# The eight residual half tiles of a unit moved behind its last output chunk, three slots apart

## The chip, the cores and the metric

The kernel runs on the 8 cores of one Trainium2 chip, the same program on every core with other data. No core talks to another. The metric is the device time of the slowest core, in microseconds; the time before is the median of three runs. The profile shows one execution, on its slowest core (core 6).

## The reference

Two decoder layers over `x` (4 sequences of 2048 tokens, 2048 wide). Each layer is, cut to what matters:

```
h    = rms_norm(x, pre_w)
proj = h @ w_in                       # 2048 x 6016 columns
ya, yb, yc, yd = four token mixers    # delta-rule state (RWKV-7), banded attention,
                                      # causal pooling, spatial gating
y    = concat(ya, yb, yc, yd) * silu(gate)
out  = x + rms_norm(y @ w_out, post_w)
```

The last line is what the change touches: the output projection, its post-norm and the addition of the residual `x`.

## The kernel before, in words

**Tiling.** Each core has half a sequence to deliver, 1024 tokens, and computes over blocks of 512 tokens. A unit is one block in one layer; `UNITS` lists eight as (layer, block, full). Six are full (0, 1, 3, 5, 6, 7), two are light (2 and 4: they only bring the recurrent state up to date). In a full unit, TensorE multiplies the block with the projection weights in chunks. A chunk is one 128 x 512 result in one of the two PSUM banks `dense`, made by 16 matmuls of 128 x 512; four chunks of a group (GA, GB, GC, Q, C, GD, VD, U) share one 2 MB weight tile in `wbuf`, of which there are two.

**The output projection of a unit is done one full unit later.** In the chunk list of unit n the 16 output chunks O0,0 to O3,3 of the full unit before stand between the A groups and GA. `Om,i` is column block m (512 wide) of token tile i (128 tokens). VectorE multiplies it with the post-norm weight into a bf16 tile (L984, into `obuf`, which is the `hT` buffer of the next unit and shows as `sb_hT`), and ScalarE squares it for the norm (L827, into `sb_aob`). After unit 7 its own 16 output chunks stand alone at the end of the program. So there are six places with output chunks: in units 1, 3, 5, 6 and 7, and at the end.

**The residual step `fo`** (u, i, h), eight per full unit: tile i of four, half h of two (1024 columns). For h = 0, VectorE first adds up the four sums of squares (L1162, L1164, L1166, one element per partition each), GpSimd takes the power -0.5 (L1321), then for both halves VectorE does `xr = obuf * scale + xr` over 128 x 1024 (L1169). The residual is in `xr`, which has two halves, one per h. It is loaded by SyncE's queue.

**SyncE's order.** At O3,0 it issues the loads of halves (0,0) and (0,1) (L1411). In `sp_fo` it waits for VectorE's result, issues the store of that half (L1418), and then the load of the half after it, for which it waits for the earlier store of the same buffer:

```
q.wait_ge(v_out, ("fo", u, i, h))
e.dma_start(out=(out_d if l else x1_d)[...], in_=xr[:, h, :])
m = 2 * i + h + 1
if 2 <= m < 8:
    res_load(q, u, m)
```

So a load is issued once the `fo` before it is done, not earlier, and the loads come one at a time. The same queue issues the 2 MB weight loads (L1336), each when a group's last chunk is done, for the group after the next.

**What sets the order.** `schedule()` gives every chunk two slots, one for each half of its 16 matmuls, and puts all other steps at slots. All five engines walk through the one list `SCHED` in that order, each doing its own part of each step. Nothing is reordered at run time: an engine that waits in one step does none of the later ones. In the slots around the change stand the chunk steps `ck`, and the recurrence: its preparation `pp`, the products `rp` (L1022 on VectorE), the solve steps `rs` (L1033 on VectorE, L564 on TensorE) and the state steps `rw`, `ru`, `rh` (L1038, L1047, L1052). A gate chunk (GA to GD) goes through ScalarE (L798) and VectorE (L978). The chunk step of the next unit's C group and its `pw` step wait for the last `fo`; they stand 32 slots behind O3,3.

**Early on** GpSimd's queue also carries 34 conversions of weights from float32 to bf16 in DRAM (L1180, `wsc_in`, `wsc_out`); the last are issued in unit 1's GA and GB groups.

Of the kernel before, what the change touches and what calls it, by code (L numbers as in the profile page):

```python
# [207 lines left out]
def schedule():  # L208
    pos, base = {}, {}
    t = 0  # L210
    for k, (n, u, g, c) in enumerate(CHUNKS):
        base.setdefault(n, t)
        pos[u, g, c] = t + 1
        t += 2
    at = {}

    def put(s, *item):
        at.setdefault(max(int(s), -1), []).append(item)

    busy = 0  # L220
    for u, (l, b, full) in enumerate(UNITS):
        b0 = base[u]
        late = u > 0 and not UNITS[u - 1][2]
        n0, ns = (b0 - 22, 5) if late else (b0 - 30, 6)
        if u == 0:
            n0, ns = -1, 0
        for i in range(4):
            put(n0 + ns * i, "na", u, i)
            put(n0 + ns * i + 2 if u else -1, "nb", u, i)
            for h in range(2):  # L230
                put(n0 + ns * i + 4 + h if u else -1, "nt", u, i, h)
        put(pos[u, "X", 0] + 2, "lo", u)
        ends = []
        for p in range(4):
            s = max(pos[u, "A%d" % p, 2] + 1, busy)
            busy = s + (5 if late else 6)
            for k in range(4):
                put(s + (0, 1, 3, 4)[k], "pp", u, p, k)
            ends.append(s + 4)
        r0 = ends[-1] + 2  # L240
        dp = 13
        for d in range(4):
            s = r0 + dp * d
            for j in range(4):
                put(s + j, "rp", u, d, j)
            for st in range(1, 7):
                put(s + 3 + st, "rs", u, d, st)
            for k in range(2):
                put(s + 10 + 3 * k, "rw", u, 2 * d + k)
                put(s + 11 + 3 * k, "ru", u, 2 * d + k)  # L250
                put(s + 12 + 3 * k, "rh", u, 2 * d + k)
        rend = r0 + dp * 3 + 15
        busy = rend + 1
        if not full:
            continue
        for g in range(4):
            put(pos[u, "C", g] + 1, "pw", u, g)
            put(pos[u, "C", g] + 4, "pm", u, g)
        gs = max(rend + 2, pos[u, "C", 3] + 6)
        for p in range(4):  # L260
            for k in range(4):
                put(gs + 3 * p + k, "gn", u, p, k)
        for i in range(4):
            t = pos[u, "Q", 3] + 2 + 6 * i
            for cc in range(2):
                put(t + cc, "as", u, i, cc)
                put(t + 2 + cc, "av", u, i, cc)
            put(t + 5, "ao", u, i)
        put(pos[u, "Q", 3] + 2 + 18 + 6, "ac", u)
        for i in range(4):  # L270
            put(pos[u, "VD", i] + 1, "sv", u, i)
            put(pos[u, "VD", i] + 2, "sw", u, i)
        for g in range(4):
            put(pos[u, "U", g] + (0 if (u, g) == (NU - 1, 3) else 2), "sg", u, g)
        for i in range(4):
            for h in range(2):
                put(pos[u, "O3", i] + 1 + h, "fo", u, i, h)
    seq = list(at.pop(-1, []))
    for k, (n, u, g, c) in enumerate(CHUNKS):
        for h in range(2):  # L280
            seq.append(("ck", n, u, g, c, h))
            seq += at.pop(2 * k + h, [])
    for s in sorted(at):
        seq += at[s]
    return seq


SCHED = schedule()
NR = 3

# [1215 lines left out]
```

## Time and profile before

| | |
|---|---|
| median of 3 runs | 2832.4 us (2829.76 to 2833.37) |
| the profiled execution, its own time | 2824.2 us |
| its span on the slowest core (6) | 2822.6 us |
| spans of the 8 cores | 2794.3 to 2822.6 us |
| mean granted TensorE clock by core | 0.885 to 0.892 of full speed |
| busy: TensorE, VectorE, ScalarE, GpSimd | 1963.8, 1175.4, 973.9, 412.2 us |

The span is the time from the first to the last instruction of a core. No engine is busy all the time, so the time is set by chains of waits between them. A row of waits says how long an engine stood idle directly before an instruction and what ended that; since the engines work in order, everything behind that instruction on the engine stood too. A row of windows gives the busy time of each engine in a stretch. The profiled execution is 8.2 us below the median.

### The profile page before, as it was taken

To read this page: it belongs to the slowest core of one execution; us is meant where nothing else is said; L and a number is where in the kernel's file an instruction comes from. 1 tells how busy PE (TensorE), PEld (TensorE's weight loads), DVE (VectorE), ACT (ScalarE), POOL (GpSimd) and SP (SyncE) were. 2 spreads that over 40 slices of the span, in tenths; PEclk is the share of its full clock that TensorE was granted. 3 is DMA by queue.
4 is the path that set the end of the run, shared out by engine and by line. 5 is a ranking of instruction groups with operands and counts; after the bars stand their busy time and mean duration, and the time that the engine had idled before them with its cause. 6 is when DMAs were issued, how large, how long until landed. Compare 5 with 4: busy or idle time off the path is not lost.

```text
span 2822.6 us, 55631 instructions; the slowest of 8 cores (2794.3 to 2822.6 us)
## 1 busy us (share of the span) xinstructions
PE 1963.8 (70%) x21868; PEld 992.8 (35%) x22208; DVE 1175.4 (42%) x1934; ACT 973.9 (35%) x1639; POOL 412.2 (15%) x681
## 2 busy tenths in 40 slices
PE   0246657655538777966886688499785978777883
PEld 0112324312224333432453344145343434344431
DVE  0124235423223455444564544357453444544342
ACT  0223224332112555225445522435441344422330
POOL 1011021220000221001211200221220022200210
PEclk9978879877769999989997799799897999998997
DMA  9799988997875343252323234432235332333324
GB/s 153 116 153 162 156 155 158 157 163 125 171 156 140 150 155 129 103 191 97 121 95 143 83 114 151 128 149 88 90 135 157 114 142 101 123 132 143 124 101 153
DMA packets 45184, 379.33 MB, mean 134 GB/s; under 512 B 5120, under 2 KB 5376, under 8 KB 22016
## 3 DMA queue, kind: packets, MB, share of 16 engines
q1 hardware_dynamic: 39600, 308.91, 33.0%
q0 software_dynamic: 5328, 66.85, 18.8%
q8 instruction: 181, 2.97, 0.4%
q14 instruction: 75, 0.61, 0.1%
HBM read 417.42 MB, written 91.23 MB: 180 GB/s over the span
## 4 chain that ended last, share of the span: by engine, by line
PE 41%; DMA 27%; DVE 10%; issue 10%; ACT 9%; POOL 2%; another core or an unknown queue 1%; SPq 1%; DVEq 0%; ACTq 0%; POOLq 0%
PE dense L544 21%; PE dense L539 8%; DMA sb_xr<-x 7%; DMA sb_wbuf<-wsc_in 6%; PE solve L564 6%; DMA sb_xt<-x 4%; DMA sb_pw<-post_norm_w 4%; DMA sb_xr<-x_scratch 2%; PE comm L564 2%; DMA wsc_in<-w_in_p 2%; DVE sb_xr L1169 2%; DVE sb_PR L1022 1%; PE dense L541 1%; ACT sb_xn L750 1%; ACT sb_xn L760 1%
## 5 line engine op out<-in xcount | busy, mean ns | idle before, releaser
L544 PE MATMUL dense<-sb_hT,sb_wbuf 128*128 128x512 bf16 (+2 forms) x4246 | 1058.0, 397 | 179.3 <-DMA sb_wbuf<-wsc_in 88.2
L544 PEld LDWEIGHTS dense<-sb_hT,sb_wbuf 128*128 128x128 bf16 x4464 | 421.4, 103 | 658.5 <-issue 280.1
L539 PE MATMUL dense<-sb_wbuf,sb_yT 128*128 128x512 bf16 x1447 | 368.0, 403 | 59.9 <-ACT sb_aob L827 21.5
L539 PEld LDWEIGHTS dense<-sb_wbuf,sb_yT 128*128 128x128 bf16 x1536 | 144.6, 102 | 219.9 <-issue 82.1
L827 ACT ACTIVATE sb_aob<-dense 128x512 bf16<-128x512 f32 x96 | 57.2, 596 | 406.5 <-DVE sb_hT L984 406.5
L1022 DVE TENSOR_TENSOR sb_PR<-solve,sb_cb 128x512 bf16<-128x512 f32 x256 | 163.5, 681 | 35.3 <-PE solve L564 34.6
L1033 DVE TENSOR_TENSOR sb_TT<-solve,sb_TT 128x512 bf16<-128x512 f32 x160 | 110.0, 687 | 156.6 <-PE solve L564 156.5
L1266 POOL TENSOR_TENSOR sb_Hf<-sb_hs,sb_sC 128x256 f32<-128x256 f32 x64 | 43.4, 677 | 809.6 <-DVE sb_hs L1047 809.6
L1169 DVE SCALAR_TENSOR_TENSOR sb_xr<-sb_hT,sb_sm,sb_xr 128x1024 f32<-128x1024 bf16 x48 | 61.6, 1283 | 239.1 <-DMA sb_xr<-x 172.8
L504 PE MATMUL comm<-sb_cb,sb_xn 128*128 128x128 bf16 x512 | 49.4, 254 | 160.2 <-ACT sb_xn L760 131.1
L564 PE MATMUL solve<-sb_PR 64*64 64x64 bf16 x4608 | 106.6, 197 | 56.5 <-DVE sb_TT L1025 39.3
L984 DVE TENSOR_TENSOR sb_hT<-dense,sb_pw 128x512 bf16<-128x512 f32 x96 | 66.1, 689 | 186.3 <-PE dense L539 119.3
L974 DVE SCALAR_TENSOR_TENSOR sb_rk<-dense,sb_pcol,sb_shb 128x512 f32<-128x512 f32 x56 | 42.0, 750 | 235.7 <-ACT sb_shb L796 233.7
L978 DVE SCALAR_TENSOR_TENSOR sb_yT<-sb_shb,dense 128x512 bf16<-128x512 f32 x96 | 65.9, 687 | 175.4 <-ACT sb_shb L798 175.1
L871 ACT CAST sb_PR<-solve 128x512 bf16<-128x512 f32 x128 | 74.8, 584 | 165.6 <-PE solve L564 165.4
L564 PEld LDWEIGHTS solve<-sb_PR 64*64 64x64 bf16 x4608 | 92.4, 113 | 72.3 <-issue 72.1
L796 ACT ACTIVATE sb_shb<-dense,sb_pcol 128x512 f32<-128x512 f32 x96 | 64.9, 683 | 151.1 <-PE dense L544 149.8
L798 ACT ACTIVATE sb_shb<-dense 128x512 f32<-128x512 f32 x96 | 56.5, 596 | 164.0 <-PE dense L544 163.8
L564 PE MATMUL comm<-sb_PR 64*64 64x64 bf16 x1408 | 72.2, 200 | 57.0 <-DVE sb_Hb L1052 44.1
L750 ACT ACTIVATE sb_xn<-sb_xt 128x1024 bf16<-128x1024 f32 x64 | 67.0, 1052 | 129.5 <-DMA sb_xt<-x 122.1
L872 ACT CAST sb_PR<-solve 128x512 bf16<-128x512 f32 x160 | 94.7, 592 | 24.1 <-PE solve L564 23.9
L541 PE MATMUL dense<-sb_wbuf,sb_hT 128*128 128x512 bf16 x358 | 98.5, 418 | 5.4 <-issue 4.4
(168 smaller groups left out, 2970.8 us busy)
## 6 DMA issues: line engine op xcount, KB each, us to landing
sb_wbuf<-wsc_in SPq DMA_DIRECT2D x49, 2048.0 KB, 8.1
sb_wbuf<-wsc_in SPq DMA_DIRECT2D x40, 1536.0 KB, 6.7
sb_wbuf<-wsc_out SPq DMA_DIRECT2D x24, 2048.0 KB, 7.9
wsc_in<-w_in_p POOLq DMA_DIRECT2D x16, 2048.0 KB, 33.1
sb_xt<-x SPq DMA_DIRECT2D x16, 1024.0 KB, 6.0
wsc_out<-w_out_p POOLq DMA_DIRECT2D x8, 2048.0 KB, 36.6
sb_xr<-x SPq DMA_DIRECT2D x32, 512.0 KB, 7.1
x_scratch<-sb_xr SPq DMA_DIRECT2D x32, 512.0 KB, 3.6
```

The source lines that it names most:

```text
L539: mm = e.matmul(P[:, :], lhsT=yT[:, k, c * 128:(c + 1) * 128], rhs=wt[:, k, :], start=s_, stop=t_)
L541: mm = e.matmul(P[:, :], lhsT=hh[:, k, c * 128:(c + 1) * 128], rhs=wt[:, k, :], start=s_, stop=t_)
L544: mm = e.matmul(P[:, 0:m], lhsT=wt[:, k, c * 128:(c + 1) * 128], rhs=hh[:, k, 512 - m:512], start=s_, stop=t_)
L564: mm = e.matmul(P[h_, cols], lhsT=lf(h_), rhs=rf(h_), start=start, stop=stop, skip_group_check=True)
L750: e.activation(out=xn[:, sl], in_=xt[:, sl], func=AF.Square, scale=D ** -0.5, accum_out=sm[:, o0 + h:o0 + h + 1])\
L871: e.copy(out=PR[:, :, 0:64], in_=tiles(SB[1][:, :], 8)).then_inc(*a_rw.hit(("LT", u, d, st)))
L872: e.copy(out=PR[:, :, 384:448], in_=tiles(SB[2][:, :], 8)).then_inc(*a_rw.hit(("L", u, d, st)))
L978: e.scalar_tensor_tensor(out=yT[:, GATES[g] + c, :], in0=ringbuf(u, g, c)[:, 0:512], scalar=1.0, in1=P[:, :], op0=ALU.add, op1=ALU.mult)\
L984: e.tensor_tensor(out=obuf(n)[:, c, m * 512:(m + 1) * 512], in0=P[:, :], in1=pw[:, m % 2, :], op=ALU.mult).then_inc(*v_ck.hit(key))
L1022: e.tensor_tensor(out=PR[:, (j // 2) * 4 + p, :], in0=SB[m % 3][:, :], in1=C_("mask"), op=ALU.mult).then_inc(*v_rw.hit(("rp", u, d, m)))
L1033: e.tensor_tensor(out=TT[:, :, :], in0=tiles(SB[0][:, :], 8), in1=TT[:, :, :], op=ALU.add).then_inc(*v_rw.hit(("TT", u, d, st)))
L1169: e.scalar_tensor_tensor(out=xr[:, h, :], in0=obuf(n)[:, i, h * 1024:(h + 1) * 1024], scalar=sm[:, 59:60], in1=xr[:, h, :], op0=ALU.mult, ...
```

## The change

One line of `schedule()`:

```diff
         for i in range(4):
             for h in range(2):
-                put(pos[u, "O3", i] + 1 + h, "fo", u, i, h)
+                put(pos[u, "O3", 3] + 1 + 3 * (2 * i + h), "fo", u, i, h)
```

`pos` is one more than a chunk's first slot. Before, `fo` (i, 0) and (i, 1) stand behind the first and the second half of the chunk that follows O3,i: two per chunk, in O3,1, O3,2, O3,3 and GA0. Now the first stands behind the first half of the chunk after O3,3, and each of the others three slots (one and a half chunks) behind the one before; the eighth is 21 slots behind the first, in GC2. At the end of the program no chunk follows O3,3, so all eight come after it. TensorE's and ScalarE's instructions stay in their order; VectorE's, GpSimd's and SyncE's move.

SyncE in unit 7, whose stretch has the output chunks of unit 6 (`wbuf` is a weight load, `xr<-` a residual load, `out<-` a store). Before:

```order
L1336 DMA sb_wbuf<-wsc_in 128x8192
L1411 DMA sb_xr<-x_scratch 128x1024 x2
L1418 DMA out<-sb_xr 128x1024 x2
L1411 DMA sb_xr<-x_scratch 128x1024
L1418 DMA out<-sb_xr 128x1024
L1411 DMA sb_xr<-x_scratch 128x1024
L1418 DMA out<-sb_xr 128x1024
L1411 DMA sb_xr<-x_scratch 128x1024
L1418 DMA out<-sb_xr 128x1024
L1411 DMA sb_xr<-x_scratch 128x1024
L1336 DMA sb_wbuf<-wsc_in 128x8192
L1418 DMA out<-sb_xr 128x1024
```

and now:

```order
L1336 DMA sb_wbuf<-wsc_in 128x8192
L1411 DMA sb_xr<-x_scratch 128x1024 x2
L1336 DMA sb_wbuf<-wsc_in 128x8192
L1418 DMA out<-sb_xr 128x1024 x2
L1411 DMA sb_xr<-x_scratch 128x1024
L1418 DMA out<-sb_xr 128x1024
L1411 DMA sb_xr<-x_scratch 128x1024
L1336 DMA sb_wbuf<-wsc_in 128x8192
L1418 DMA out<-sb_xr 128x1024
L1411 DMA sb_xr<-x_scratch 128x1024
L1418 DMA out<-sb_xr 128x1024
L1411 DMA sb_xr<-x_scratch 128x1024
```

The first row is GA's weights. GB's stood between the sixth and the seventh half and now stand in front of the first store; GC's (the eighth row) and, further on, Q's now stand between the residual's transfers too.

VectorE at the same place. Before, from O3,0's chunk on:

```order
L984 TENSOR_TENSOR sb_hT<-dense,sb_pw 128x512
L1033 TENSOR_TENSOR sb_TT<-solve,sb_TT 128x512
L1162 TENSOR_SCALAR sb_sm<-sb_ssq 128x1
L1164 TENSOR_TENSOR sb_sm<-sb_ssq 128x1
L1166 TENSOR_TENSOR sb_sm<-sb_sm 128x1
L1169 SCALAR_TENSOR_TENSOR sb_xr<-sb_hT,sb_sm,sb_xr 128x1024
L1033 TENSOR_TENSOR sb_TT<-solve,sb_TT 128x512
L984 TENSOR_TENSOR sb_hT<-dense,sb_pw 128x512
L1169 SCALAR_TENSOR_TENSOR sb_xr<-sb_hT,sb_sm,sb_xr 128x1024
L1033 TENSOR_TENSOR sb_TT<-solve,sb_TT 128x512
```

and now, from the second `fo` in GA1 on:

```order
L1169 SCALAR_TENSOR_TENSOR sb_xr<-sb_hT,sb_sm,sb_xr 128x1024
L1022 TENSOR_TENSOR sb_PR<-solve,sb_cb 128x512 x2
L1025 TENSOR_TENSOR sb_TT<-sb_PR,sb_cb 128x512
L978 SCALAR_TENSOR_TENSOR sb_yT<-sb_shb,dense 128x512
L1033 TENSOR_TENSOR sb_TT<-solve,sb_TT 128x512
L1162 TENSOR_SCALAR sb_sm<-sb_ssq 128x1
L1164 TENSOR_TENSOR sb_sm<-sb_ssq 128x1
L1166 TENSOR_TENSOR sb_sm<-sb_sm 128x1
L1169 SCALAR_TENSOR_TENSOR sb_xr<-sb_hT,sb_sm,sb_xr 128x1024
L1033 TENSOR_TENSOR sb_TT<-solve,sb_TT 128x512
L978 SCALAR_TENSOR_TENSOR sb_yT<-sb_shb,dense 128x512
```

Leaving out the three one-element steps, one to four instructions stood between two of L1169 in this unit; now three to eleven do.

VectorE at the end of the program, as one piece of the difference:

```order
-L984 TENSOR_TENSOR sb_hT<-dense,sb_pw 128x512 x13
-L1162 TENSOR_SCALAR sb_sm<-sb_ssq 128x1
-L1164 TENSOR_TENSOR sb_sm<-sb_ssq 128x1
-L1166 TENSOR_TENSOR sb_sm<-sb_sm 128x1
-L1169 SCALAR_TENSOR_TENSOR sb_xr<-sb_hT,sb_sm,sb_xr 128x1024
-L984 TENSOR_TENSOR sb_hT<-dense,sb_pw 128x512
```

and what stands there now:

```order
L984 TENSOR_TENSOR sb_hT<-dense,sb_pw 128x512 x16
L1162 TENSOR_SCALAR sb_sm<-sb_ssq 128x1
L1164 TENSOR_TENSOR sb_sm<-sb_ssq 128x1
L1166 TENSOR_TENSOR sb_sm<-sb_sm 128x1
L1169 SCALAR_TENSOR_TENSOR sb_xr<-sb_hT,sb_sm,sb_xr 128x1024 x2
```

The first residual half stood behind the 13th output chunk and now stands behind the 16th.

## Rows read from the trace of the kernel before

**Rows 1.** The page: the span, the chain that ended last, and L1169.
```profile
span 2822.6 us, 55631 instructions; the slowest of 8 cores (2794.3 to 2822.6 us)
...
PE dense L544 21%; PE dense L539 8%; DMA sb_xr<-x 7%; DMA sb_wbuf<-wsc_in 6%; PE solve L564 6%; DMA sb_xt<-x 4%; DMA sb_pw<-post_norm_w 4%; DMA sb_xr<-x_scratch 2%; PE comm L564 2%; DMA wsc_in<-w_in_p 2%; DVE sb_xr L1169 2%; DVE sb_PR L1022 1%; PE dense L541 1%; ACT sb_xn L750 1%; ACT sb_xn L760 1%
...
L1169 DVE SCALAR_TENSOR_TENSOR sb_xr<-sb_hT,sb_sm,sb_xr 128x1024 f32<-128x1024 bf16 x48 | 61.6, 1283 | 239.1 <-DMA sb_xr<-x 172.8
```

**Rows 2.** Waits in the five stretches with output chunks: us, times, longest.
```profile
DVE sb_xr L1169 <- DMA sb_xr<-x: 68.1, 7, 19.8
...
DVE sb_xr L1169 <- DMA sb_xr<-x: 33.5, 7, 6.6
...
DVE sb_xr L1169 <- DMA sb_xr<-x: 33.7, 7, 5.9
...
DVE sb_xr L1169 <- DMA sb_xr<-x: 37.4, 7, 7.5
...
DVE sb_xr L1169 <- DMA sb_xr<-x_scratch: 32.1, 7, 6.3
```

**Rows 3.** Windows: length, busy PE, PEld, DVE, ACT, POOL (instructions), PEclk, DMA, GB/s.
```profile
741.00:850.00 109.00, 47.49 (x594) 24.59 (x602) 27.41 (x47) 13.13 (x27) 5.08 (x9) 0.67 0.78 166
850.00:900.00 50.00, 43.40 (x692) 23.38 (x702) 20.26 (x33) 13.29 (x25) 1.24 (x2) 0.97 0.57 144
1224.00:1285.00 61.00, 33.48 (x363) 15.86 (x367) 20.13 (x36) 10.44 (x22) 3.92 (x6) 0.78 0.53 177
1285.00:1342.00 57.00, 40.62 (x170) 16.30 (x172) 24.20 (x35) 35.83 (x50) 11.69 (x16) 0.94 0.27 101
1739.00:1803.00 64.00, 27.73 (x124) 10.62 (x123) 22.89 (x39) 19.78 (x32) 9.85 (x13) 0.76 0.59 181
...
2135.00:2205.00 70.00, 36.85 (x463) 19.03 (x471) 25.75 (x45) 10.30 (x22) 3.43 (x6) 0.73 0.49 152
2205.00:2251.00 46.00, 43.94 (x774) 24.49 (x784) 21.22 (x34) 15.44 (x29) 1.24 (x2) 1.00 0.25 94
2508.00:2573.00 65.00, 36.76 (x469) 19.35 (x477) 25.16 (x44) 10.01 (x23) 3.43 (x6) 0.76 0.48 162
```

**Rows 4.** Timeline, SyncE's queue in unit 3: start, us, what is issued.
```profile
1217.95 0.33 SPq L1336 DMA_DIRECT2D sb_wbuf<-wsc_in  x1
1218.32 0.91 SPq L1411 DMA_DIRECT2D sb_xr<-x  x2
...
1240.01 0.38 SPq L1411 DMA_DIRECT2D sb_xr<-x  x1
```

**Rows 5.** Timeline, VectorE in unit 3: first, third and last of eight L1169.
```profile
1228.39 1.29 DVE L1169 SCALAR_TENSOR_TENSOR sb_xr<-sb_hT,sb_sm,sb_xr 128x1024 f32<-128x1024 bf16 x1 [3.15 <-DMA sb_xr<-x]
...
1238.24 1.28 DVE L1169 SCALAR_TENSOR_TENSOR sb_xr<-sb_hT,sb_sm,sb_xr 128x1024 f32<-128x1024 bf16 x1 [5.12 <-DMA sb_xr<-x]
...
1274.74 1.28 DVE L1169 SCALAR_TENSOR_TENSOR sb_xr<-sb_hT,sb_sm,sb_xr 128x1024 f32<-128x1024 bf16 x1 [4.02 <-DMA sb_xr<-x]
```

**Rows 6.** Windows of L798 alone, gate chunks GB0 to GC3 of unit 6.
```profile
2210.00:2251.00 41.00, 4.78 (x8) 1.00 0.28 105
```

**Rows 7.** Tile sb_xr, loads and stores, in 1200:2700 and in 700:850.
```profile
DMA to landing us min/median/max: 2.6/4.6/11.2
...
DMA to landing us min/median/max: 2.7/6.9/30.5
```

**Rows 8.** Timeline at the end: ScalarE's O2,3 and O3,0; first and last L1169.
```profile
2767.27 0.60 ACT L827 ACTIVATE sb_aob<-dense 128x512 bf16<-128x512 f32 x1 [2.77 <-DVE sb_hT L984]
...
2770.72 0.60 ACT L827 ACTIVATE sb_aob<-dense 128x512 bf16<-128x512 f32 x1 [2.77 <-DVE sb_hT L984]
...
2772.92 1.29 DVE L1169 SCALAR_TENSOR_TENSOR sb_xr<-sb_hT,sb_sm,sb_xr 128x1024 f32<-128x1024 bf16 x1 [0.86 <-POOL sb_sm L1321]
...
2818.38 1.28 DVE L1169 SCALAR_TENSOR_TENSOR sb_xr<-sb_hT,sb_sm,sb_xr 128x1024 f32<-128x1024 bf16 x1 [5.17 <-DMA sb_xr<-x_scratch]
```

**Rows 9.** Line L1249, GpSimd's longest step in the preparation of the recurrence.
```profile
L1249 POOL TENSOR_TENSOR sb_tp<-sb_rk,sb_tp x32: 1260/1266/1809, 184.9 to 2454.3; 128x512 f32<-128x512 f32 x32
```

## The prediction, as it was put on record

> **What bounds the kernel now.** I read the page first, for the chain that ended last. The residual load (`sb_xr<-x` and `sb_xr<-x_scratch`) holds 7% and 2% of it, some 250 us of 2822.6, though it moves little data; and the `fo` addition L1169, 48 instructions of 1.283 us, has 239.1 us of idle time directly before it [rows 1]. So I looked for where that idle time stands. It is in the five stretches in which a unit carries the output chunks of the unit before: 68.1, 33.5, 33.7, 37.4 and 32.1 us of waiting for the load, in seven waits each [rows 2]. These add up to 204.8 us; nearly all of the rest, 33 us, is at the end of the program.
>
> The windows say whether anybody else could use this time [rows 3]. In the four later stretches TensorE was busy 33.5 of 61, 27.7 of 64, 36.9 of 70 and 36.8 of 65 us, at a granted clock of 0.73 to 0.78. In the window right behind one of them (2205 to 2251) it was busy 43.9 of 46 us, at clock 1.00. So TensorE stands while VectorE stands: VectorE does L984 on each output chunk, a bank comes free only after that, and there are two. A wait of VectorE inside `fo` therefore lies on the path. DMA was at a share of 0.48 to 0.59 there, so it was not out of bandwidth.
>
> Why does each `fo` wait? The timeline shows the round trip. The third L1169 started at 1238.24 and took 1.28; SyncE issued the next load at 1240.01 [rows 4, 5], after the store. The median landing of a transfer of this tile is 4.6 us, loads and stores together [rows 7]. From the first to the last of the eight it is 46.35 us, 6.6 us for each of the seven steps [rows 5]. In the order they stand two per chunk. Eight gate chunks took 41 us, 5.1 us a chunk [rows 6], so the order asks for a half every 2.6 us and the loop gives one every 6.6. Three slots are 7.7 us. The chain of loads just fits into that.
>
> **The change part by part.** Nothing is added or taken away: 48 L1169, 72 one-element steps, 24 powers on GpSimd, 48 loads and 48 stores are all there as before. Three things move.
>
> *(a) The four later stretches: minus 89 us.* The time that can come back is bounded twice. By VectorE it is its waits, 33.5 + 33.7 + 37.4 + 32.1 = 136.7 us [rows 2]. By TensorE it is the time in which it did nothing in these windows: 27.5 + 36.3 + 33.1 + 28.2 = 125.1 us [rows 3]. I take the second. From it go two things.
>
> First, waits that stay. The mean loop of 6.6 us is under 7.7, but single ones are not: the longest waits were 6 to 7.5 us where the order left little time ahead of them, and weight loads now stand nearer. The two first loads were issued 0.4 us behind a 2 MB weight load, at 1218.32, and the first L1169 could start at 1228.39 [rows 4, 5], so behind weights a landing takes up to 10 us and the loop some 12, a wait of up to 4. In eight slots there is one weight load, so two or three of the seven halves may meet one. I take 5 us a stretch, 20 in all (between 0, no half meets one, and 7 x 4 = 28 a stretch, each does).
>
> Second, VectorE's own work moves into the gate chunks. It is 8 x 1.28 us and four times about 0.5 of one-element steps and 0.9 of waiting for GpSimd's power (the idle time before the first L1169 of the last eight [rows 8]), together 15.8 us a stretch. TensorE was busy 96% of the window behind the unit 6 stretch while VectorE was busy 21.2 of 46, and 71% behind the unit 3 stretch with VectorE at 24.2 of 57 [rows 3]. So VectorE has room, but a 1.28 us step in front of L978 or L1033 can hold TensorE up. Between 0 and 15.8 us a stretch I take 4, a quarter, since VectorE is under half busy and a bank is free ahead; 16 in all. 125 - 20 - 16 = 89.
>
> *(b) The first stretch, in unit 1: minus 40 us.* The waits are 68.1 us and TensorE did nothing for 61.5 of 109 [rows 2, 3]. But here the weight conversions share the DMA engines: a landing took up to 30.5 us [rows 7], and the DMA share was 0.78. If the bytes of the window (109 us x 166 GB/s = 18.1 MB) had to pass at a full share, 0.78 x 109 = 85 us would be left, 24 us less. If each of the late halves in addition meets a long landing, as 19.8 us in one wait, most of the 24 is gone. The other end is 61. The conversions end in this stretch and the window behind runs with TensorE busy 43.4 of 50 us at a DMA share of 0.57, so part of the bytes can spill there. I take 40, between 10 and 61.
>
> *(c) The end: plus 10 us.* The first residual half stood behind O3,0 and now waits for O3,3. The output chunks there come every 3.45 us (2767.27, 2770.72) [rows 8], so it starts 3 x 3.45 = 10.4 us later. The serial loop behind it, 2772.92 to 2818.38, 45.5 us for seven steps, has nothing in it that changes: L984 of three chunks left it, but VectorE was waiting there anyway. No chunk behind can hide it. Bounds: 8 to 12.
>
> Priced at nothing: the later step that waits for the last `fo`, the C group and its `pw` step. The last `fo` now stands 11 slots, some 28 us at the pace of [rows 6], ahead of C's first chunk. If a `fo` came 28 us late, this wait would return. The next unit's input loads stand behind it in SyncE's queue too, 13 slots on. GpSimd's power gets no new neighbour that is longer than 1.27 us [rows 9]. The weight loads lose nothing: SyncE waits for a `fo` ahead of them at most as long as VectorE does, and each has a whole group, 20 us, until it is needed.
>
> Sum: -89 - 40 + 10 = -119. Against the profiled execution, 2824.2 - 119 = 2705.2; the median of the runs is 8.2 us higher, so I predict **2713 us**.
>
> **A rule against it: who shares a port.** L1249 on GpSimd reads two tiles of SBUF and took 1.27 us in the median and 1.81 at most, L1169 never more than about 1.29 in the rows above [rows 5, 8, 9]; in units 3 and 5 the new place of `fo` is beside the preparation, where L1249 runs. If one had to wait out the other, 16 of L1169 would cost up to 1.27 us each, 20 us less gain. The Trainium skill, SBUF — State Buffer, section "SBUF: two separate sides", says that a VectorE instruction with two SBUF inputs and a GpSimd instruction that reads SBUF exclude each other, the second waiting for the first to end. The 0.54 us by which L1249's longest exceeds its median is in line with it; by that rule the result would be up to 20 us higher.
>
> **The rivals.**
>
> 1. *The loads land late in the new place, and it is slower.* Place: SyncE's queue in GA to GC, with three weight loads. To lose, the 119 us must be gone and the 10 us of the end remain: waits of some 205 us as before. Over five stretches of seven waits that is 5.9 us each on top of 7.7, a loop of 13.6 us in place of 6.6, so landings of 11 to 12 us. There the time is 2832 + 10 = 2842 us, and each further microsecond of the loop adds 35; the point from which it loses is 13.3 us. For it: 30.5 us in unit 1, and the 10 us behind a weight load. Against: a median of 4.6 and a longest of 11.2 from unit 3 on [rows 7]. The Trainium skill, DMA: Bandwidth & Descriptors, section "Queues, rings and completion order", has descriptors of one queue consumed in the order of the ring, so a residual load behind 2 MB waits for them; the 10 us agree. Chance 0.04.
>
> 2. *Half of it comes back as waits.* Loops of 10.5 us, as behind a weight load, for most halves: 2.8 x 7 = 20 us a stretch in place of 5, and 10 in unit 1. The gain is 89 - 60 + 10 - 10 = 29 us: 2803 us. Chance 0.11.
>
> 3. *All of the waits go.* No landing is late, VectorE's moved work is hidden, and the higher clock behind stretches without a standstill gives a little: -137 - 61 + 10 = -188, 2644 us. Chance 0.15.
>
> 4. *The port.* GpSimd and VectorE hinder each other in units 3 and 5: 2733 us. Chance 0.06.
>
> 5. *It was hidden anyway.* TensorE, or the recurrence's chain of L564 and L1033, would bound these stretches as soon as VectorE stops waiting, and VectorE's 15.8 us would be fully paid: 125 - 63 - 20 leaves 42 us, of which a quarter might come through such a bound, and unit 1 would stay at DMA's pace. That pays the 10 us of the end and no more. The window at 96% speaks for a bound close behind, the busy 28 to 37 of 61 to 70 us against it. 2832 us, within 0.2%. Chance 0.03.
>
> **How the numbers follow.** My forecast has the remaining 0.61. The point is its time, 2713. The range takes in the port, nearly all of the forecast's own bounds (gain in the later stretches 50 to 130, in unit 1 10 to 61) and half each of rivals 2 and 3: **2660 to 2775 us**. A difference of 0.2%, 5.7 us, is about what a measurement of this kernel can tell from none. Faster by more than that: the forecast and rivals 2, 3 and 4, **0.93**. Within: rival 5, **0.03**. Slower: rival 1, **0.04**.
>
> **What would show it.** L1169's idle time on `sb_xr` loads falls from 238 us to about 33 at the end plus 25 to 50 elsewhere. The stretch from O3,0 to GC3 in units 3, 5, 6 and 7 is 20 to 25 us shorter each. The mean granted clock rises slightly. The end from the 13th output chunk on is 10 us longer. I am wrong if L1169 still waits over 100 us outside the end, if L978 or TensorE's solve steps gain waits of over 10 us a stretch on VectorE, or if unit 1 keeps its time.

## The result, and the profile after

| | before | after |
|---|---|---|
| median | 2832.9 us (4 runs) | 2752.0 us (4 runs) |
| the profiled execution | 2824.2 us | 2751.2 us |
| its span on the slowest core | 2822.6 us (core 6) | 2749.4 us (core 2) |

By the medians the change takes 81 us off, by the ratio 78. The ratio to before is 0.9725, 95% interval 0.9711 to 0.9738; a second measurement of it on another chip (e5 below) gave 0.9733, 0.9707 to 0.9758. I predicted 2713 us, 119 less: direction and range (2660 to 2775) held, the size was half again too large. (Medians, here and below, take in some runs in which one half of the chip ran at a lower clock; the ratios leave these out, so I compare by ratios.)

The page of the changed kernel, the rows that answer to [rows 1]:

```profile
PE dense L544 19%; PE dense L539 10%; DMA sb_wbuf<-wsc_in 7%; PE solve L564 6%; DMA sb_xt<-x 5%; DMA sb_pw<-post_norm_w 4%; DMA sb_xr<-x 4%; PE comm L564 2%; DMA x_scratch<-sb_xr 2%; DMA wsc_in<-w_in_p 2%; DMA sb_xt<-x_scratch 2%; DMA sb_xr<-x_scratch 1%; PE dense L541 1%; ACT sb_xn L750 1%; DVE sb_xr L1169 1%
...
L1169 DVE SCALAR_TENSOR_TENSOR sb_xr<-sb_hT,sb_sm,sb_xr 128x1024 f32<-128x1024 bf16 x48 | 62.3, 1299 | 117.4 <-DMA sb_xr<-x 74.4
```

The residual loads fell from 9% of the chain to 5%, and L1169's idle time from 239.1 to 117.4 us. Where it still stands is told by the waits in the five stretches, in the order of [rows 2] (us, times, longest):

```profile
DVE sb_xr L1169 <- DMA sb_xr<-x: 58.1, 4, 48.3
...
DVE sb_xr L1169 <- DMA sb_xr<-x: 3.5, 1, 3.5
...
DVE sb_xr L1169 <- DMA sb_xr<-x: 2.7, 2, 1.4
...
DVE sb_xr L1169 <- DMA sb_xr<-x: 10.1, 2, 6.4
...
DVE sb_xr L1169 <- DMA sb_xr<-x_scratch: 3.9, 2, 2.2
```

In units 3, 5, 6 and 7 there are 20.2 us where 136.7 stood: the loop of some 6.6 us a half fits into three slots nearly always. In unit 1 there are 58.1 where 68.1 stood, and 48.3 of them are one single wait.

To see what each stretch gained I took, in the traces of all eight cores, the start of ScalarE's instruction on each chunk (L827, L798), and the mean over the cores of the time from O3,0 to GD0 in each unit, and at the end from O3,0 to the last instruction. The column "to X0" is from GD0 of unit 1 to X0 of unit 2.

```
                      unit 1  to X0  unit 3  unit 5  unit 6  unit 7    end
before                 204.5   75.6   174.5   166.4   158.8   148.5   50.2
the change             194.8   74.7   152.7   147.7   143.5   130.5   57.4
the change again, e5   197.9   75.0   152.7   146.0   140.5   131.2   59.2
```

Of each stretch I take the mean of the two profiles of the change: unit 1 gives 8.1 us, units 3 to 7 give 21.8 + 19.6 + 16.8 + 17.6 = 76 us, the end takes 8.1. All other parts are within 2 us, save one of 2.6 in e5, except that the way to O3,0 of unit 1, where the conversions run, differs by a few microseconds from one execution to another (733.4 before, 739.8 and 734.8 after).

Two windows of the slowest core, unit 1's O3,0 to the first halves and the long wait behind them, then one of unit 6 (columns as in [rows 3]):

```profile
748.00:777.00 29.00, 21.65 (x308) 10.73 (x306) 8.60 (x16) 7.30 (x16) 1.69 (x3) 0.94 1.00 212
777.00:851.00 74.00, 24.54 (x392) 13.07 (x392) 14.69 (x25) 8.07 (x16) 2.27 (x4) 0.68 0.93 141
...
2119.00:2169.00 50.00, 42.16 (x671) 22.42 (x664) 29.20 (x49) 12.11 (x24) 2.95 (x5) 0.97 0.51 164
```

In unit 6 TensorE is now busy 84% of the window where the residual steps start, at a clock of 0.97; VectorE is busy 58% of it, where it was busy 46% of the window behind the unit 6 stretch, without these steps [rows 3]. Over the four whole stretches (mean of the eight cores and of both profiles) TensorE stood idle for 96 us where it had stood for 160, and was busy 12 us less. In unit 1 TensorE is busy a third of 74 us, and the DMA share is 0.93.

What happened in unit 1, in the timeline: SyncE's queue, GpSimd's conversions, and VectorE's third half:

```profile
769.35 0.33 SPq L1336 DMA_DIRECT2D sb_wbuf<-wsc_in  x1
776.85 9.39 SPq L1418 DMA_DIRECT2D x_scratch<-sb_xr  x2
824.05 0.33 SPq L1411 DMA_DIRECT2D sb_xr<-x  x1
...
771.12 0.56 POOL L1180 DMA_DIRECT2D wsc_out<-w_out_p  x1
...
781.80 0.61 POOL L1180 DMA_DIRECT2D wsc_out<-w_out_p  x1
...
794.71 0.57 POOL L1180 DMA_DIRECT2D wsc_out<-w_out_p  x1
...
842.37 1.28 DVE L1169 SCALAR_TENSOR_TENSOR sb_xr<-sb_hT,sb_sm,sb_xr 128x1024 f32<-128x1024 bf16 x1 [48.34 <-DMA sb_xr<-x]
```

The store of the first half was issued at 776.85. SyncE could issue the load into the same buffer only when that store had landed, and it did so at 824.05, 47 us later; the load took until 842. Three conversions, each of which writes 2 MB, had been issued at 771, 782 and 795, and the weight load of 769 was on its way too. In the old order the standstill on the first halves had drawn the chunks out, so that one conversion was issued at 803, behind the sixth of the eight halves, and two at 836 to 837, behind the last:

```profile
802.70 0.61 POOL L1180 DMA_DIRECT2D wsc_out<-w_out_p  x1
...
836.25 1.12 POOL L1180 DMA_DIRECT2D wsc_out<-w_out_p  x2
```

### The profile page after: what moved, and what is told of

Read it like the earlier page. It is cut to its first block, busy times and chain, and to the rows that moved or that the text cites. A ratio compares the mean times of both kernels' runs of the same rounds, so it can differ in the third digit from the quotient of the medians.

```text
span 2749.4 us, 55956 instructions; the slowest of 8 cores (2726.5 to 2749.4 us)
## 1 busy us (share of the span) xinstructions
PE 1996.9 (73%) x22208; PEld 986.3 (36%) x22208; DVE 1178.3 (43%) x1934; ACT 973.9 (35%) x1639; POOL 414.2 (15%) x681
## 4 chain that ended last, share of the span: by engine, by line
PE 41%; DMA 27%; ACT 10%; DVE 10%; issue 9%; POOL 2%; DVEq 0%; SPq 0%; ACTq 0%; POOLq 0%
PE dense L544 19%; PE dense L539 10%; DMA sb_wbuf<-wsc_in 7%; PE solve L564 6%; DMA sb_xt<-x 5%; DMA sb_pw<-post_norm_w 4%; DMA sb_xr<-x 4%; PE comm L564 2%; DMA x_scratch<-sb_xr 2%; DMA wsc_in<-w_in_p 2%; DMA sb_xt<-x_scratch 2%; DMA sb_xr<-x_scratch 1%; PE dense L541 1%; ACT sb_xn L750 1%; DVE sb_xr L1169 1%
## 5 line engine op out<-in xcount | busy, mean ns | idle before, releaser
L544 PE MATMUL dense<-sb_hT,sb_wbuf 128*128 128x512 bf16 (+1 forms) x4464 | 1099.4, 396 | 132.1 <-DMA sb_wbuf<-wsc_in 91.2
L539 PE MATMUL dense<-sb_wbuf,sb_yT 128*128 128x512 bf16 x1536 | 380.4, 398 | 48.8 <-ACT sb_aob L827 25.2
L827 ACT ACTIVATE sb_aob<-dense 128x512 bf16<-128x512 f32 x96 | 57.2, 596 | 316.5 <-DVE sb_hT L984 316.5
L984 DVE TENSOR_TENSOR sb_hT<-dense,sb_pw 128x512 bf16<-128x512 f32 x96 | 66.3, 690 | 228.5 <-PE dense L539 157.4
L871 ACT CAST sb_PR<-solve 128x512 bf16<-128x512 f32 x128 | 74.8, 584 | 225.7 <-PE solve L564 225.4
L564 PE MATMUL solve<-sb_PR 64*64 64x64 bf16 x4608 | 107.8, 197 | 56.9 <-DVE sb_TT L1025 43.1
L978 DVE SCALAR_TENSOR_TENSOR sb_yT<-sb_shb,dense 128x512 bf16<-128x512 f32 x96 | 65.8, 685 | 161.1 <-ACT sb_shb L798 161.0
L564 PE MATMUL solve<-sb_TT,sb_PR 64*64 64x64 bf16 x2560 | 72.7, 197 | 83.5 <-DVE sb_TT L1033 58.7
L564 PEld LDWEIGHTS solve<-sb_PR 64*64 64x64 bf16 x4608 | 93.4, 114 | 73.7 <-issue 73.5
L798 ACT ACTIVATE sb_shb<-dense 128x512 f32<-128x512 f32 x96 | 56.6, 596 | 165.9 <-PE dense L544 165.7
L1169 DVE SCALAR_TENSOR_TENSOR sb_xr<-sb_hT,sb_sm,sb_xr 128x1024 f32<-128x1024 bf16 x48 | 62.3, 1299 | 117.4 <-DMA sb_xr<-x 74.4
L564 PEld LDWEIGHTS solve<-sb_TT,sb_PR 64*64 64x64 bf16 x2560 | 55.3, 111 | 155.9 <-issue 155.9
```

Of the source, the lines that this page charges most:

```text
L539: mm = e.matmul(P[:, :], lhsT=yT[:, k, c * 128:(c + 1) * 128], rhs=wt[:, k, :], start=s_, stop=t_)
L544: mm = e.matmul(P[:, 0:m], lhsT=wt[:, k, c * 128:(c + 1) * 128], rhs=hh[:, k, 512 - m:512], start=s_, stop=t_)
L564: mm = e.matmul(P[h_, cols], lhsT=lf(h_), rhs=rf(h_), start=start, stop=stop, skip_group_check=True)
L871: e.copy(out=PR[:, :, 0:64], in_=tiles(SB[1][:, :], 8)).then_inc(*a_rw.hit(("LT", u, d, st)))
L978: e.scalar_tensor_tensor(out=yT[:, GATES[g] + c, :], in0=ringbuf(u, g, c)[:, 0:512], scalar=1.0, in1=P[:, :], op0=ALU.add, op1=ALU.mult)\
L984: e.tensor_tensor(out=obuf(n)[:, c, m * 512:(m + 1) * 512], in0=P[:, :], in1=pw[:, m % 2, :], op=ALU.mult).then_inc(*v_ck.hit(key))
```

## The experiments

Each was compared with the kernel before on the same chip. How far one lies under the change is the difference of two such ratios; only e6 to e8 ran on a chip on which the change itself was measured too (e5). The means of the stretches are in one table behind the last of them.

**e1, the end in its old place.**

```diff
-                put(pos[u, "O3", 3] + 1 + 3 * (2 * i + h), "fo", u, i, h)
+                put(pos[u, "O3", i] + 1 + h if u == NU - 1 else pos[u, "O3", 3] + 1 + 3 * (2 * i + h), "fo", u, i, h)
```

> The change, but with the eight residual steps of the last unit left where they were, two per chunk from O3,1 on. My theory prices the later start at the end of the program at three output chunks, 3 x 3.45 = 10.4 us, of which the change's own profile shows only 3.5 us between O3,0 and the end (55.4 us in place of 51.9). If the start is what counts and the loop behind it merely happened to run faster, this kernel is 8 to 10 us faster than the change: about 2743 us. The rival: the loop is also slowed by the output chunks between its steps, and the end costs the same either way: 2749 to 2753 us.

Ratio 0.9693 (0.9656 to 0.9729), some 9 to 11 us under the change, whose two ratios are 0.9725 and 0.9733; the intervals overlap. The end took 51.7 us in place of 57.4 and 59.2, a mean of the eight cores. So the new place costs 6.6 us there, not the 3.5 that core 2 against core 6 had suggested: one core is too few to read 5 us from. In the means of the eight cores the first L1169 starts 9.2 us later, and the loop behind it is 2.6 us shorter (42.5 us from the first to the last L1169, against 45.1 in e1, where output chunks stand between them). So the rival, that those chunks slow the loop, holds for a part.

**e2, unit 1 in its old place** (`if u == 0` in the same expression).

> The change, but with the residual steps that stand in unit 1 left in their old place. The change's profile has the stretch from O3,0 to GD0 of unit 1 only 13 us shorter than before, where I had 40. If that is what the new place is worth there, this kernel is 10 to 15 us slower than the change: 2762 to 2767 us. The rival, that the new place in unit 1 is worth nothing because the DMA engines set the pace there in both: 2750 to 2754 us. If it were worth the 40 us, 2790 us.

Ratio 0.9744 (0.9717 to 0.9771), profiled time 2753.8 us: the same as the change within the measurement. The stretch of unit 1 took 203.0 us, against 196.4 for the change. By the stretches the new place is worth some 7 us there and not 13, and far from 40.

**e3, the last three conversions 24 chunks later.** They stand then in the groups VD and U of unit 1, not in units 2 and 3 as the expectation has it.

```diff
-            CAST_AT[3 * (_n - 5)] = _n
+            CAST_AT[3 * (_n - 5) + (24 if _n >= len(casts) - 3 else 0)] = _n
```

> The change, with the last three weight conversions issued 24 chunks later than now, in units 2 and 3, so that they are not in flight while unit 1's residual steps run. My theory: the store and the load between unit 1's second and third residual half landed only after 65 us because three conversions were issued within 24 us just then, where the old order's standstill had spread them over 34 us and started them later. Then most of the 48.3 us wait goes and 25 to 35 us come back: 2717 to 2727 us. The rival: the DMA engines had to move these bytes at some time and the later units lose what unit 1 wins, or the two weight loads of 2 MB in front are what made it late: 2742 to 2752 us.

Ratio 0.9648 (0.9614 to 0.9683), about 0.8% or 23 us under the change. The stretch of unit 1 fell from 196.4 to 147.8 us, so 49 us came back, more than I had expected, and 29 were lost again behind it (to X0: 103.6 in place of 74.9). The longest landing of a residual transfer in unit 1 fell from 53.9 to 11.2 us. The loss is one wait, in the waits of 880 to 1000:

```profile
ACT sb_xn L750 <- DMA sb_xt<-x: 31.7, 2, 30.4
```

The conversions now met the load of unit 2's input. So the conversions were the cause of the 48 us (the weight loads stayed where they were), and in their new place they made another load late: each theory holds for a part.

**e4, two slots.**

> The change with two slots between the residual steps in place of three: 5.1 us at the pace of unit 6. My theory is a serial loop of some 6.6 us a step (result, store, next load, next result), which three slots just hold. With two it waits 1.5 us a step and more behind weight loads, 7 x 1.5 to 2.5 us in each of the four later stretches, 42 to 70 us together, but less where VectorE would have idled anyway: 2775 to 2815 us. The rival, that any place behind O3,3 will do because only the output chunks needed VectorE: 2748 to 2756 us.

Ratio 0.9788 (0.976 to 0.9816), profiled time 2760.8 us. The waits on the residual load in units 3 to 7 rose from 20.2 to 66.1 us, in the range that the loop of 6.6 us gives. But the four stretches together took 589 us against 572, only 17 more, so the time came out between my theory and its rival. Of the waits that came back over the gate chunks, little more than a third was paid. In part of that time VectorE would have stood anyway: its wait for ScalarE in front of L978 is 19 us shorter than with three slots (89 and 70 us in the four stretches, mean of the eight cores). Whether that is the whole reason was not tried.

**e5, the change again**, for the chip of e6 to e8.

> The change itself, unaltered, so that the three kernels beside it can be set against it on one chip. All theories: a ratio to before of 0.9725 within its interval, 0.971 to 0.974. A ratio outside 0.968 to 0.977 would say that chips differ by as much as the effects that I am after.

The ratio was 0.9733 (0.9707 to 0.9758).

**e6, loads issued two halves ahead**, on top of the change.

```diff
-        m = 2 * i + h + 1
+        m = 2 * i + h + 2
         if 2 <= m < 8:
             res_load(q, u, m)
```

> The change, with each residual load issued two halves ahead: SyncE stores half m, waits for that store to land, and loads half m + 2 into the same buffer at once, in place of half m + 1 after the next result. The loop is then store, load and result over two halves, some 10 us for two or 5 us a half, in place of 6.6. My theory says the waits on the residual load that are left (20 us in units 3 to 7, the one of 48 us in unit 1, 33 us at the end) are this loop's: 10 us at the end, 10 to 15 us in the later stretches and some of unit 1's go, 20 to 30 us less than the change. The rival: the waits that are left are loads and stores that land late behind weight loads and conversions, whenever they are issued, and SyncE, now standing on a store's landing, issues the weight loads later: no gain, or 5 to 10 us slower.

Ratio 0.9632 (0.9598 to 0.9667), some 28 us under the change on the same chip. What ended L1169's idle time over the whole program:

```profile
  DMA sb_xr<-x: 51.3, 5
  DMA sb_xr<-x_scratch: 28.8, 6
```

The first row is all in unit 1, the second at the end; in units 3 to 7 no wait on a residual load is left. These stretches took 553.7 us against 572.4: if all of it is put down to the 20.2 us of waits, they were worth 18.7, a far higher price than e4 has for waits of the same kind, and no run tells why. The end gave 4 us, where I had expected 10, and unit 1 only 2.

**e7, the same early loads in the kernel before.**

> The same early loads in the kernel before, with the residual steps still two per chunk behind O3,0 to O3,3. My theory: what the old order paid was 6.6 us of loop where the order gave 2.6; with a loop of 5 us a quarter of it goes, 7 x 1.6 us in each of six places, 60 to 70 us, ratio 0.976 to 0.98. The rival, that the change gained by taking VectorE's steps away from the output chunks and not by their distance, gives 0.99 to 1.0 here, since no step moves.

Ratio 0.9965 (0.9948 to 0.9982): 10 us, where I had expected 60 to 70. The stretches did not move (202.4, 174.5, 165.7, 157.6 and 149.7 us), the end took 45.0 in place of 50.2. SyncE's queue in unit 3 tells why:

```profile
1228.07 0.38 SPq L1418 DMA_DIRECT2D x_scratch<-sb_xr  x1
1235.08 0.33 SPq L1411 DMA_DIRECT2D sb_xr<-x  x1
1235.50 0.39 SPq L1418 DMA_DIRECT2D x_scratch<-sb_xr  x1
1241.37 0.33 SPq L1411 DMA_DIRECT2D sb_xr<-x  x1
```

Between a store and the load behind it SyncE stands 7.0 and 5.9 us on the store's landing, and the next store waits behind that. The loop did not get shorter (46.8 us from the first to the last of the eight L1169 in unit 3, 46.35 before); it only runs through the store's landing instead of the load's. The expectation overlooked that one queue does both. In e6 it does no harm; there the order asks for a half only every three slots. The result lies where the rival had it, 0.99 to 1.0, but it does not decide for the rival: since the loop kept its length, e7 says only that the old order gains nothing from loads issued this way. How far distance and place count is taken up below the table.

**e8, VectorE's addition shortened.** `xr[:, h, 0:64]` and 64 columns of `obuf` in L1169 in place of 1024.

> The change with the residual addition cut from 1024 to 64 columns of each half (the other 960 are left out: the stored half keeps the loaded residual there), with all loads, stores, waits and one-element steps as they are. It takes away about 1.15 us of VectorE from each of 48 steps. I priced VectorE's moved work at 4 us of 15.8 in each of four stretches: so 2 to 4 us a stretch and 8 x 1.2 = 9 us at the end, 20 to 27 us less than the change. If VectorE's work is fully on the path, 55 us less; if it is hidden everywhere but at the end, 9 us less.

Ratio 0.9588 (0.9567 to 0.9609), 41 us under the change. In line L1169 of its trace the duration is the second number behind "x48":

```profile
L1169 DVE SCALAR_TENSOR_TENSOR sb_xr<-sb_hT,sb_sm,sb_xr x48: 277/283/1134, 771.1 to 2701.7; 128x64 f32<-128x64 bf16 x48
```

The median of the 48 fell by 1.00 us, from 1.283. In units 3 to 7 these are 32 us, and the stretches took 545.9 us against 572.4: 26.5 us, or 83% of it. It is not the loop that got shorter with the addition: L1169's waits on the residual load in these stretches were 22.8 us against 20.2. VectorE's work in the gate chunks is mostly on the path, though VectorE is busy only half of the time. I had expected 20 to 27 us; the last unit's end gave another 7 and unit 1 another 5.

**e9, four slots.**

> The change with four slots, 10.2 us, between the residual steps; the last then stands four slots ahead of the C group that waits for it. My theory: three slots left 20 us of waits on the residual load in units 3 to 7; with four the 6.6 us loop has 3.6 us to spare and 10 to 15 us of these go, so 5 to 12 us less than the change, unless C's chunks now wait for the last step. The rival: what is left in these stretches is VectorE's own work, which four slots do not change: 2735 to 2745 us, a ratio of 0.972 to 0.974 as the change.

Ratio 0.9614 (0.9585 to 0.9644), 1.1% or 31 us under the change (measured on other chips), more than either theory said. Units 3 to 7 took 552.7 us, 19.7 less. The waits on the residual load there fell to 9.3 us, that is by 10.9. Another wait of VectorE fell with them: in front of L1047, a state step of the recurrence, on TensorE's L564, from 19 to 4 us in the four stretches (mean of the eight cores). The two together are more than the 19.7 us, so they are not paid in full, and no run tells their shares.

**e10, conversions spread over unit 3**, at the chunks numbered 122, 134 and 166 in the list, which are A0,0, O0,0 and C0 (the expectation names A1,0 for the first).

> The change with the last three weight conversions issued in unit 3 (at its chunks A1,0, O0,0 and C0), one at a time, where moving them by 24 chunks had put them together in front of an input load of unit 2 and given back 28 of the 48 us won in unit 1. My theory: unit 1's stretch keeps the 48 us and each conversion alone costs 0 to 6 us where DMA has room (a share of 0.2 to 0.3 in unit 3), so 30 to 45 us less than the change, ratio 0.957 to 0.963. The rival: a conversion costs its 10 us wherever it is, since every load behind it lands later: 15 to 22 us less, ratio 0.965 to 0.968.

Ratio 0.959 (0.9569 to 0.9612), about 40 us under the change. Unit 1's stretch took 146.6 us, to X0 74.8, and unit 3's rose from 152.7 to 156.5. But that is not all. The table leaves out the way from X0 to O3,0 of unit 3: it took 139.1 us in e9, on the same chip, and 151.9 here, and nearly all of the difference stands between A3,2 and O0,0, where the second conversion was issued. On the profiled core, in the waits of 1100 to 1145:

```profile
DVE sb_hT L984 <- DMA sb_pw<-post_norm_w: 18.6, 1, 18.6
```

The load of the post-norm weights, issued 0.9 us ahead of the conversion, landed after 19 to 22 us on the eight cores, where it took 8 to 11 in e9, and the first output chunk waited for it. So the three conversions cost 17 us in unit 3, three quarters of them by this one meeting, in place of the 29 us of e3. The first, at A0,0, cost nothing that shows.

**e11, the end of e1, the loads of e6 and the conversions of e10 in one.**

> The change with the residual steps of the end in their old place, the residual loads issued two halves ahead, and the conversions spread over unit 3. If the three act in different places they add up: 7 to 10, 20 to 28 and 30 to 45 us, together 57 to 80 us less than the change, a ratio of 0.945 to 0.953 to the kernel before. The rival is that the early loads and the spread conversions heal the same wait in unit 1 and that the end gains nothing from early loads: 45 to 55 us, 0.953 to 0.957.

Ratio 0.9463 (0.9442 to 0.9484), median 2691.1 us. This is 75 us under the change, at the upper end of the sum of the three: nearly all of what they give adds up. The end took 46.5 us.

**e12, the same with four slots.**

> The three combined as before, with four slots between the residual steps in place of three. If four slots and early loads remove the same waits (each alone took some 19 us from the stretches of units 3 to 7, where 20 us of waits on the residual load stood), nothing is left for the fourth slot and the ratio stays at 0.945 to 0.948. The rival: four slots also help because VectorE's work is spread thinner over the gate chunks, which the early loads do not do: another 5 to 15 us, ratio 0.941 to 0.945.

Ratio 0.9492 (0.9452 to 0.9533), median 2690.5 us, no different from e11 within the intervals. Units 3 to 7 took 557.8 us against 560.7: units 5 to 7 took 5.7 us less, where four slots alone had won 17.7, and unit 3, in which the conversions stand, 2.8 more. So beside early loads most of what the fourth slot won in e9 is already gone.

```
                      unit 1  to X0  unit 3  unit 5  unit 6  unit 7    end
e1  end old            198.5   75.0   153.2   146.1   139.8   130.3   51.7
e2  unit 1 old         203.0   75.4   152.8   147.2   139.4   133.4   59.0
e3  casts +24          147.8  103.6   153.2   146.5   139.0   130.2   57.5
e4  two slots          200.0   75.1   156.3   151.0   145.6   136.4   59.4
e6  early loads        194.5   75.0   150.4   143.1   133.6   126.6   54.3
e7  early, old order   202.4   75.3   174.5   165.7   157.6   149.7   45.0
e8  short addition     191.8   74.8   148.0   140.3   132.1   125.5   51.4
e9  four slots         191.6   74.8   150.7   141.9   133.5   126.6   58.5
e10 casts spread       146.6   74.8   156.5   145.9   139.2   132.5   58.8
e11 three together     142.7   75.0   155.0   143.4   134.7   127.6   46.5
e12 with four slots    140.5   74.9   157.8   140.8   132.9   126.3   45.5
```

## Why the prediction was right, and where it was not

**What bounds it: the waits were right, the share of the distance is not shown.** L1169's waits on the serial loop stood on the path of each stretch, and the change took them from 136.7 to 20.2 us. Distance has a part in it: two slots in place of three bring 46 us of waits and 17 us of time back (e4). But the change also moves the steps away from the output chunks, and no run has the one without the other. With two slots, and 66 us of waits left, the four stretches took 589 us where they had taken 648 before: 59 of the 76 us are there already. ScalarE's wait for VectorE's L984 on the output chunks fell from 82 to 36 us with two slots as with three (four stretches, mean of the eight cores), which speaks for the place. Steps behind O3,3 but one slot apart were not tried, so how the gain divides between distance and place stays open.

**(a), the later stretches: 89 us predicted, 76 measured.** The waits that stay were right (20 us predicted, 20.2 in the trace, worth up to 18.7 by e6). The term that was mis-sized is VectorE's moved work. I let it cost a quarter of 15.8 us a stretch, 16 in all, since VectorE is under half busy. By e8, 32 us of it cost 26.5. With the measured terms the sum is 125.1 - 18.7 - 26.5 = 80, before the one-element steps and the power, which e8 left in. That this comes near 76 does not prove the start of 125.1, which no run tests by itself: 64 us came back as idle time of TensorE and 12 as shorter busy time, at a granted clock by core of 0.894 to 0.899 in place of 0.885 to 0.892.

**(b), unit 1: 40 us predicted, 8 measured (7 by e2).** This is the step that failed, and with 32 us it is most of the error; 8 lies under even my low bound. I bounded it from below with 10 us, by "each of the late halves meets a long landing", and then took a value near the middle because the bytes could spill into the window behind. What I left out is that the conversions are themselves steps of the order. When the chunks run faster, they are issued closer together, 24 us for three in place of 34, and now around the first two stores of the loop, in place of behind its sixth and its last. The load of the third half had to wait for a store of 47 us and then land itself. e3 shows that without the three the stretch is 49 us shorter, e10 that in unit 3 they cost 17 us, most of it where one meets the load of the post-norm weights.

**(c), the end: plus 10 predicted, plus 8.1 measured**, 6.6 by e1. The later start is the price: 9.2 us in the mean of the eight cores, for 10.4 predicted. The loop behind it, which I had taken as unchanged, took 42.5 us against 43.6 before.

**Priced at nothing.** The C group and the next input loads did not wait: from Q3 to C0 it took 3.5 to 5.6 us in each of the five units, before and after, and ScalarE's waits for input loads over the whole program were 128 us before and 124 after (means of the eight cores). The last `fo` is far enough ahead.

**The signs that I named.** L1169's waits on residual loads fell to 108 us in the whole program, 78 of them outside the end; I had put 25 to 50 there. From O3,0 to GC3 units 3, 5, 6 and 7 became 21, 20, 17 and 18 us shorter, where I had 20 to 25 for each. The clock rose as said.

**The port.** The rule would have made it 2733 us if it held for all halves in units 3 and 5. The trace has the collision once on each core: on the profiled one L1249 on GpSimd began at 1299.19, VectorE's L1169 at 1299.41, and that one took 2.13 us in place of 1.28.

```profile
1299.19 1.27 POOL L1249 TENSOR_TENSOR sb_tp<-sb_rk,sb_tp 128x512 f32<-128x512 f32 x1
1299.41 2.13 DVE L1169 SCALAR_TENSOR_TENSOR sb_xr<-sb_hT,sb_sm,sb_xr 128x1024 f32<-128x1024 bf16 x1 [0.88 <-POOL sb_sm L1321]
```

That is 0.85 us, and it fits what the Trainium skill says of two SBUF inputs against a GpSimd instruction that reads SBUF (SBUF — State Buffer, "SBUF: two separate sides"): the later one waits for the earlier to end. The slots make L1169 wait in this way only there, so by this trace the rule holds and costs L1169 about one microsecond, not 20. L1249 is not GpSimd's longest step in the preparation, as rows 9 and the prediction have it: L1260 took 1.6 us in the median before and reads SBUF too. In unit 5 L1169 began in the last 0.1 us of it, twice on each core, and kept its 1.28 us. The other way round, once on each core GpSimd's L1246 began 0.5 us behind an L1169 and took 1.28 us, where it took 0.62 before.

**The rivals.** The slower case needed a loop of over 13.3 us in all stretches; in unit 1 only one step of the seven was that long, and in units 3 to 7 only 20 us of waits were left. "Half of it comes back" came true in unit 1 alone, and not by weight loads, but by conversions. "Hidden anyway" is refuted by 76 us, yet its argument about VectorE's 15.8 us being paid was nearer than my own.

## What to carry to other kernels

A step that waits on a serial loop (result, issue of its store and of the next load, that load's landing) wants a distance in the order as long as that loop, here three slots of 2.6 us for 6.6, and a place where its waiting holds up little. Work on an engine that is half idle is not free if the engine works in order and others wait for its small steps: measure it by shortening the step. The price of a wait is not one number either: 46 us of them cost 17, 20 others up to 19. And when stretches become faster, look at what else is issued by position in them: transfers that were spread by a standstill move together and meet the loads that the gain depends on.

## What the runs showed of the hardware

A residual store of 512 KB landed after 47 us, and the next after 54, when three converting transfers of 2 MB were issued within 24 us around them, against a median of 4.6 us for this tile from unit 3 on [rows 7]. Once the three were away the longest landing in the same stretch was 11.2 us. A single conversion, issued 0.9 us behind the load of the post-norm weights, went with a landing of 19 to 22 us for that load, against 8 to 11 without it (e10, e9).

Of a residual store and a load issued 0.4 us apart, the second took longer to land. Before, where most loads go out behind a store, it was 3.3 us for stores and 6.7 for loads (medians of units 3 to 7, profiled core). In e7, where most stores go out behind a load, it was 5.5 for stores and 5.0 for loads.
